# The first mixture of experts: rows of two pairs gathered by one selection, and the empty blocks moved to where the lanes meet

### Which function is being tuned?

```python
wts = (g_w[:, None] * e_p / jnp.sum(e_p, axis=-1, keepdims=True)).reshape(-1)
eid = (g_sel[:, None] * EXPERTS_PER_GROUP + e_i).reshape(-1)   # two of 32 experts for each token
...
def run(args):                                   # one block: rows of one expert
    tok, wt, e = args
    xb = h_pad[tok]                              # gather of the block's rows
    hid = jax.nn.silu(xb @ w_gate[e]) * (xb @ w_up[e])
    return (hid @ w_down[e]) * wt[:, None]
...
out = jnp.zeros((n_tok + 1, d), h.dtype).at[buf_tok].add(ys.reshape(cap, d))
```

### Which lines change?

A selection now holds 128 different columns, the rows of two pairs (four blocks). TensorE gathers one half of the width (c = 0) for the next two pairs in the first pair's step, and the other half (c = 1) in the second's, with one turn of four transposes in each. The loop runs over two pairs at a time, so the number of pairs is rounded up to an even one. Where blocks are left over, they used to be the last ones, which lane 1 takes first; now they are placed in the middle, where the lanes meet, with later blocks shifted behind them, and an empty block takes the expert of its neighbour. VectorE works out the blocks' experts (the plan) after the first selection and stands all five remaining low parts of the tokens ahead of the plan's end. The last pair's selection for the scatter is made from the kept columns, one pair earlier.

```diff
+        def quad(j, u):
+            return slice((2 * j + u) * SLOTS, (2 * j + u + 1) * SLOTS)
...
+                def rows_out(count, c, first=False):
+                    act.wait_ge(sems["xtok_mm"], 2 * count - 1 + c)
+                    act.activation(xtok[:, c * 512:c * 512 + 512], ps[:, tok_row_bank(l, c, first), :], ACT.Copy).then_inc(sems["xtok_ready"], 1)
...
-                        gathered(i + 2)
+                        rows_out(s + 2, j)
+                        if j == 1:
+                            turned_out(s + 2)
...
-                with act.Fori(0, pairs - 1) as i:
-                    pair(i, False)
+                with act.Fori(0, final) as s:
+                    pair(s, 0, False)
+                    pair(s, 1, False)
+                pair(final, 0, True)
...
-                def gather(count, first=False):
+                def gather(count, first=False, halves=(0, 1)):
                     pe.wait_ge(sems["sel_ready"], count)
-                    for c in range(2):
+                    for c in halves:
...
-                            ins = pe.matmul(ps[lane(u, h), 2 + w, 0:HALF], xg[:, k, lane(u, h)], weights[u][:, h * HALF:(h + 1) * HALF],
+                            ins = pe.matmul(ps[lane(u, h), 2 + w, 0:HALF], xg[:, k, lane(u, h) if j is None else quad(j, u)], weights[u][:, h * HALF:(h + 1) * HALF],
...
-                def pair(i):
-                    pe.wait_ge(sems["xg_ready"], i + 1)
...
-                    gather(i + 2)
+                def pair(s, j, last):
+                    i = 2 * s + j
+                    if j == 0:
+                        pe.wait_ge(sems["xg_ready"], s + 1)
+                    products(i, j, lambda: None)
+                    if not last:
+                        gather(s + 2, halves=(j,))
                     pe.wait_ge(sems["hid_ready"], i + 1)
                     turn_hid(4)
-                    turn(i + 2)
+                    if not last:
+                        turn(s + 2, (j,))
...
-                    block_ranks(cur, cc("rank"))
-                    half_blocks(cur)
+                    share_of(cur, 0.25, MAXB // 4)
+                    both, spare, end, shift = (halves[:, q:q + 1] for q in range(1, 5))
+                    dve.tensor_scalar(both, halves[:, 0:1], 2.0, None, ALU.mult)
+                    link(dve.scalar_tensor_tensor(spare, halves[:, 0:1], 4.0, cur[:, NE - 1:NE], ALU.mult, ALU.subtract))
+                    dve.tensor_scalar(shift, spare, float(SLOTS), None, ALU.mult)
...
+                    later = M1[:, 0, 0:2 * nt].rearrange("p (n k) -> p n k", k=2)
+                    link(dve.tensor_scalar(later, slotf[:, 0:nt, :], end, shift, ALU.is_ge, ALU.mult))
+                    link(dve.tensor_tensor(slotf[:, 0:nt, :], slotf[:, 0:nt, :], later, ALU.add))
                     build(0)
-                    for q in range(3, 6):
+                    past = rsc[:, 10, 0:1]
+                    link(dve.tensor_scalar(past, cc("rank"), both, 0.0, ALU.subtract, ALU.max))
+                    link(dve.tensor_scalar(past, past, spare, None, ALU.min))
+                    link(dve.tensor_tensor(past, cc("rank"), past, ALU.subtract))
+                    block_ranks(cur, past)
...
+                    for q in range(3, 8):
                         token_low(q)
                     dve.wait_ge(pos_mm, 2)
...
-                    token_low(6)
-                    token_low(7)
                     weights()
...
-                def pair(i):
-                    dve.wait_ge(sems["sel_ready"], i + 1)
-                    dve.wait_ge(sems["xtok_mm"], 2 * i + 2)
-                    build(2 * nt + 2 * nt * i)
+                def pair(s, j, last):
+                    i = 2 * s + j
+                    if j == 0 and not last:
+                        dve.wait_ge(sems["sel_ready"], s + 1)
+                        dve.wait_ge(sems["xtok_mm"], 2 * s + 2)
+                        build(2 * nt + 2 * nt * s)
```

More of the change, by code:

```diff
@@ L235, in hybrid_program @@
         blkf = sb("blkf", [1, MAXB + 2])
-        blki = sb("blki", [1, 2 * MAXB + 3], I32)
+        blki = sb("blki", [1, 2 * MAXB + 4], I32)
         NEW = MAXB + 2
+        FINAL = 2 * MAXB + 3
         fresh = E[0:1, 2560:2560 + MAXB + 1]
@@ L240, in hybrid_program @@
         own = E[0:1, 2688:2688 + MAXB]
-        halves = E[:, 2672:2674]
+        halves = E[:, 2672:2678]
         iota2 = E[:, 4608:4608 + PAIR]
         lane_step = E[:, 4736:4736 + PAIR]
+        iota_last = E[:, 4864:4864 + PAIR]
         qp = xT[:, 1, 0:4, :]
@@ L1126, in experts, with turned_out @@
                     token_high(q)
-                def gathered(count, first=False):
-                    for c in range(2):
-                        act.wait_ge(sems["xtok_mm"], 2 * count - 1 + c)
-                        act.activation(xtok[:, c * 512:c * 512 + 512], ps[:, tok_row_bank(l, c, first), :], ACT.Copy).then_inc(sems["xtok_ready"], 1)
+                def rows_out(count, c, first=False):
+                    act.wait_ge(sems["xtok_mm"], 2 * count - 1 + c)
+                    act.activation(xtok[:, c * 512:c * 512 + 512], ps[:, tok_row_bank(l, c, first), :], ACT.Copy).then_inc(sems["xtok_ready"], 1)
+                def turned_out(count):
                     act.wait_ge(sems["xg_mm"], count)
@@ L1133, in gathered @@
                     act.activation(xg, ps[:, at:at + 2, :].rearrange("p b (k s) -> p (b k) s", s=PAIR), ACT.Copy).then_inc(sems["xg_ready"], 1)
+                def gathered(count, first=False):
+                    for c in range(2):
+                        rows_out(count, c, first)
+                    turned_out(count)
                 gathered(1, True)
@@ L1161, in experts @@
                 pairs = act.value_load(blki[0:1, MAXB:MAXB + 1], min_val=NE // 2, max_val=MAXB // 2)
+                final = act.value_load(blki[0:1, FINAL:FINAL + 1], min_val=NE // 4 - 1, max_val=MAXB // 4 - 1)
                 act.sem_inc(sems["y_ready"], 1)
                 act.sem_inc(sems["y_stored"], 64)
-                def pair(i, last):
+                def pair(s, j, last):
+                    i = 2 * s + j
                     act.wait_ge(sems["gu_mm"], 2 * i + 3)
@@ L1819, in experts @@
                         tokens(q)
+                    for q in range(5, 8):
+                        tokens(q)
                     pe.wait_ge(m_ready, 2)
                     pe.matmul(ps[0:1, 2, 0:MAXB], rsc[:, 7, 0:1], ident[:, 0:MAXB], start=True, stop=True).then_inc(pos_mm, 1)
-                    for q in range(5, 8):
-                        tokens(q)
                 else:
@@ L1848, in gather, with turn @@
                         ins.then_inc(sems["xtok_mm"], 1)
[L1850 to L1855, removed]
+                def turn(count, halves=(0, 1)):
+                    for c in halves:
+                        pe.wait_ge(sems["xtok_ready"], 2 * count - 1 + c)
+                        for k in range(4 * c, 4 * c + 4):
+                            ins = pe.transpose(ps[:, turn_bank(l) + c, (k % 4) * PAIR:(k % 4 + 1) * PAIR], xtok[:, k * P:(k + 1) * P], ident)
+                    if c == 1:
+                        ins.then_inc(sems["xg_mm"], 1)
                 def keep_x(t):
@@ L1873, in experts, with inner @@
                     pairs = pe.value_load(blki[0:1, MAXB:MAXB + 1], min_val=NE // 2, max_val=MAXB // 2)
+                    final = pe.value_load(blki[0:1, FINAL:FINAL + 1], min_val=NE // 4 - 1, max_val=MAXB // 4 - 1)
                     pe.sem_inc(sems["gu_mm"], 2)
                 pe.sem_inc(sems["y_mm"], 1)
-                def inner(w, k, weights):
+                def inner(w, k, weights, j=None):
                     for u in range(2):
                         for h in range(2):
-                            ins = pe.matmul(ps[lane(u, h), 2 + w, 0:HALF], xg[:, k, lane(u, h)], weights[u][:, h * HALF:(h + 1) * HALF],
+                            ins = pe.matmul(ps[lane(u, h), 2 + w, 0:HALF], xg[:, k, lane(u, h) if j is None else quad(j, u)], weights[u][:, h * HALF:(h + 1) * HALF],
                                             start=k == 0, stop=k == KC - 1)
@@ L1960, in experts, with products @@
                     return
-                def pair(i):
-                    pe.wait_ge(sems["xg_ready"], i + 1)
+                def products(i, j, beside):
                     for w in range(2):
@@ L1968, in pair @@
                         for k in range(KC):
-                            ins = inner(w, k, [slab(2 * w + u, (KC, DE))[:, k, :] for u in range(2)])
+                            ins = inner(w, k, [slab(2 * w + u, (KC, DE))[:, k, :] for u in range(2)], j)
                         ins.then_inc(sems["gu_mm"], 1)
-                    gather(i + 2)
+                        if w == 0:
+                            beside()
+                def pair(s, j, last):
[5 more added lines that the diff above has]
+                        gather(s + 2, halves=(j,))
                     pe.wait_ge(sems["hid_ready"], i + 1)
```

(82 more changed lines are left out.)

### What does the profiler show before the change?

How to read it: one execution, slowest core, us unless ns; L and a number is a source line. 1 busy time by engine, 2 the same in 40 slices (tenths; PEclk the granted TensorE clock), 3 DMA queues, 4 the chain that set the end, 5 groups by cost and what they waited for, 6 DMA issues and landing times.

```text
span 2229.7 us, 39366 instructions
## 1 busy us (share of the span) xinstructions
PE 1954.6 (88%) x15912; PEld 1418.7 (64%) x15912; DVE 1082.2 (49%) x2053; ACT 603.7 (27%) x1241; POOL 13.3 (1%) x21
## 2 busy tenths in 40 slices
PE   7999998898968779898767677699999999999998
PEld 4744654554534447674434343388989888998997
DVE  5677541111211116742111111167888787787876
ACT  4436632222212224531001111124341012444001
POOL 0000000000000010000000000000000000000000
PEclk9999999998989999999888888899999999999999
DMA  8289249979799995249999999953344546235552
GB/s 352 76 347 428 94 160 403 419 308 418 311 429 429 422 422 231 114 151 405 428 428 429 429 429 428 426 212 114 114 175 185 189 176 253 93 123 199 188 189 96
DMA packets 51699, 625.55 MB, mean 281 GB/s; under 512 B 6928, under 2 KB 7952, under 8 KB 13456
## 3 DMA queue, kind: packets, MB, share of 16 engines
q1 hardware_dynamic: 45008, 611.30, 67.0%
q0 software_dynamic: 1792, 6.29, 0.9%
q10 hardware_dynamic: 4800, 6.56, 0.8%
HBM read 614.43 MB, written 9.70 MB: 280 GB/s over the span
## 4 chain that ended last, share of the span: by engine, by line
PE 58%; DMA 28%; DVE 10%; issue 2%; ACT 2%; SPq 1%; POOL 0%; ACTq 0%; POOLq 0%; DVEq 0%
DMA ring<-in_ex_gate 13%; DMA ring<-in_ex_up 11%; PE ps L1879 11%; PE ps L1407 6%; PE ps L1408 6%; PE ps L1409 6%; PE ps L2037 4%; PE ps L2038 4%; PE ps L2039 4%; PE ps L1846 2%; PE ps L1886 2%; DMA ring<-in_w_layer 2%; PE ps L1754 1%; PE ps L1430 1%; DVE w_lo L2928 1%
## 5 line engine op out<-in xcount | busy, mean ns | idle before, releaser
L1879 PE MATMUL ps<-ring,E 128*32 128x256 f32 x5312 | 365.2, 438 | 168.5 <-DMA ring<-in_ex_gate 97.7
L1879 PEld LDWEIGHTS ps<-ring,E 128*32 128x32 f32 x5312 | 210.6, 126 | 330.1 <-issue 264.9
L1409 PE MATMUL ps<-hn_hi,w_lo 128*128 128x256 f32 x928 | 262.5, 283 | 0.0
L1886 PE MATMUL ps<-ring,E 128*32 128x512 f32 x1344 | 166.0, 636 | 26.5 <-DMA ring<-in_ex_down 25.4
L1409 PEld LDWEIGHTS ps<-hn_hi,w_lo 128*128 128x128 f32 x928 | 177.8, 192 | 0.0
L2827 DVE TENSOR_TENSOR E<-E,ps 128x256 f32<-128x256 f32 x25 | 10.5, 421 | 313.9 <-PE ps L1879 313.9
L1130 ACT ACTIVATE hT<-ps 128x512 f32<-128x512 f32 x84 | 50.1, 597 | 358.2 <-PE ps L1846 358.2
L1407 PE MATMUL ps<-hn_hi,w_lo 128*128 128x256 f32 x480 | 138.3, 288 | 1.7 <-DVE w_lo L2928 1.7
L1408 PE MATMUL ps<-hn_lo,w_lo 128*128 128x256 f32 x480 | 135.7, 283 | 0.0
L2928 DVE TENSOR_TENSOR w_lo<-ring,w_hi 128x4096 fp32r<-128x4096 f32 x30 | 132.8, 4425 | 1.0
L1407 PE MATMUL ps<-hn_hi,w_hi 128*128 128x256 f32 x448 | 126.9, 283 | 0.0
(11 more groups left out here) (561 smaller groups left out, 3688.5 us busy)
## 6 DMA issues: line engine op xcount, KB each, us to landing
ring<-in_ex_up SPq DMA_DIRECT2D x64, 2048.0 KB, 18.8
ring<-in_ex_gate SPq DMA_DIRECT2D x62, 2048.0 KB, 17.4
ring<-in_ex_down SPq DMA_DIRECT2D x60, 2048.0 KB, 19.1
ring<-in_w_layer SPq DMA_DIRECT2D x56, 2048.0 KB, 8.5
ring<-in_w_static SPq DMA_DIRECT2D x33, 2048.0 KB, 15.1
ring<-in_ex_down SPq DMA_DIRECT2D x8, 1024.0 KB, 20.4
y_rows<-E ACTq DMA_DIRECT2D x100, 64.0 KB, 7.5
E<-in_w_layer SPq DMA_DIRECT2D x2, 2048.0 KB, 12.9
```

Of the source, the lines that this page charges most:

```text
L1409: return pe.matmul(out, lo, xhi, start=False, stop=last)
L1879: ins = pe.matmul(ps[lane(u, h), 2 + w, 0:HALF], xg[:, k, lane(u, h)], weights[u][:, h * HALF:(h + 1) * HALF], start=k == 0, stop=k == KC - 1)
L1886: ins = pe.matmul(ps[lane(u, c), bank, :], hid[:, m % 2, lane(u, m // 2)], slab(4 + u, (EC, D))[:, m, half_cols(c)], start=m == 0, stop=m ...
```

### What were the times without the change?

| | before |
|---|---|
| median of 3 runs | 2232.02 us (2228.52 to 2232.56) |
| profiled execution, its own time | 2231.42 us |
| its span | 2229.7 us |
| PE busy | 1954.6 us (88%) |
| DVE busy | 1082.2 us (49%) |
| ACT busy | 603.7 us (27%) |
| DMA moved | 625.55 MB, mean 281 GB/s |
| mean granted TensorE clock | 0.949 |
| chain of waits, by engine | PE 58%, DMA 28%, DVE 10% |
| on the chain: in_ex_gate and in_ex_up loads | 13% and 11% |
| on the chain: gate and up products (both mixtures, L1879) | 11% |
| on the chain: gather matmuls (both mixtures, L1846) | 2% |

### What was predicted before the run?

The first mixture was taken as mostly bound by expert loads at 429 GB/s, with three stretches bound by TensorE. Shorter gathers and a later first gather gave 2232.0 - 15.4 + 0.6 = 2217 us, range 2205 to 2226.

### What happened to the run time?

The edit saved 1.1% of the run time.

The changed kernel takes 2204.02 us as the median of four runs (2201.49 to 2212.89), the kernel before 2232.29 us (2228.52 to 2233.01, four runs). The ratio is 0.9888 with a 95% interval of 0.9868 to 0.9909: it is faster, by 25 us by the ratio. The profiled execution, at 2212.89 us with a span of 2211.2 us, is the slowest of the four; before, it was 2231.42 us with a span of 2229.7 us.

What follows compares the result with a forecast made beforehand.

Steps and rivals of the forecast that it cites:

- the placement of the empty block: First mixture: if blocks are odd, the empty block moves to the last pair, filling idle DMA time: up to 8 us more.
- the shorter gathers: First mixture's TensorE-bound stretches: eight matmuls per pair instead of sixteen, eight gathers on the chain, 8 x 1.93 = 15.4 us saved.
- the limit: A pair loading one expert, 6.3 MB, needs 14.7 us at 429 GB/s; taken as a risk, not a term.
- The cost of the later plan: Start of the first mixture: VectorE's block plan ahead of five token copies ends the first gather about 0.6 us later.
- The rival, a falling clock: Pairs with one load: TensorE gaps lower the clock, products grow about 3 us in eight pairs, 2240 us; slower given 0.03.

### Why was the prediction right, and where its terms were wrong?

The forecast was 2217 us with a range of 2205 to 2226; the changed kernel took 2204.0 us in the first comparison (0.9888 of before) and 2208.5 in the second (0.9894). The direction and the stage were right, and so was what makes the stage shorter: idle DMA time is removed from the stretches of the first mixture in which loads waited for TensorE. Idle DMA time between 312 and 600 us fell from 38.7 us to 14.8, and the layer behind the mixture starts 18.2 us earlier in a run whose span is 18.5 us shorter. But the larger part of the gain was ascribed to the wrong half of the change.

**The main cause is the placement of the empty block.** With it alone, and the old gathers, the kernel took 2216.5 us, 15.5 less than the kernel before beside it; with the shorter gathers (for two pairs at once) alone it took 2221.8, 10.2 less. There are 51 blocks for 26 pairs, so one block is empty. It used to come first in lane 1, so the second pair brought no new expert and DMA was idle; and later a pair with two new experts was followed by one with none. Moved to the middle, where the lanes meet, it makes every load of lane 1 come one pair earlier. With the placement alone, DMA share rose from 0.64 to 0.96 between 312 and 350 us and from 0.74 to 0.98 between 450 and 500, and the last pair loads one expert in place of two. The prediction named this, as a condition (if the number of blocks is odd) and as up to 8 us, by filling the idle time of the start alone and without a working for the 8. That is the mis-sized term: it measured 15.5. DMA was idle for 13.7 us between 312 and 350 us, and for another 13 between 450 and 500. The list of load issues before, with nothing between 437.62 and 471.18 us, would have shown that a shift by one pair also meets this second hole. Not all of it reached the end: at 590 us the kernel with the placement alone was 7.6 us and one expert load ahead (the same two gate loads at 590.38 us against 597.97), together 22 us by 14.7 us for a load, and at the stage's end 12.9 us were left.

**The shorter gathers were put at 15.4 us, eight gathers on the chain of waits times 1.93 us; alone they brought 10.2, the later start of the stage included.** The saving per TensorE-bound pair was sized well: pairs followed each other at 13.87 us in place of 15.70, 1.83 less. What failed is the count. The prediction named the limit, that a pair with one new expert needs 14.7 us of DMA, and then set it aside because DMA had idle time before. With the two-pair gathers alone, the chain held four whole gathers in place of eight: two pairs of the first stretch ran at 13.87 us and the third then waited 13.93 us for a load, so that three periods that took 47.1 us before took 46.2. In the changed kernel five pairs in a row with one new expert each took 76.9 us (420.86 to 497.77), 15.4 us each: that is 6.29 MB of weights and 0.26 MB of stored rows at the 426 GB/s of 450 to 500 us. Against the 15.7 us of a TensorE-bound pair before, such a pair has 0.3 us to give and not 1.93.

The Trainium skill (DMA: Bandwidth & Descriptors, section "Where 436 GB/s comes from") puts the ceiling of a core's 16 ports at 435 GB/s. The trace agrees: over 95 us of the kernel before DMA was busy throughout and moved 429 GB/s.

**The cost of the later plan was put at 0.6 us.** The prediction had the plan of the blocks ahead of the five remaining token copies on VectorE. Only its first part stands there; its end stands behind all five, where before it stood ahead of the last two. The first products started 3.0 us later (315.64 against 312.64), and the plan itself stood 3.3 us later. The first gather ended 2.8 us later (312.78 against 309.99), which the prediction put at 0.6. VectorE's last token copy accounts for 1.3 of that (310.70 against 309.43). The rest the prediction didn't see: in TensorE's queue the plan's small matmul now stands ahead of the gather and waited for VectorE 3.29 us, until 307.04; the granted clock between 297 and 312 us was 0.89 where it had been 1.00, and four gather matmuls took 1.77 and 1.91 us where they had taken 1.08 and 1.07. Behind the plan SyncE takes another 11.3 us to its first load (311.59 to 322.89, in the second profiled run of the changed kernel). With the whole plan put ahead of the token copies that load went out 3.3 us earlier, and the time was 2206.7 against 2208.5 us, which the spread covers. So no run shows what the late plan costs in the end.

**The rival, a falling clock, came once and not in eight pairs.** The prediction gave 2240 us for the case that shorter gathers leave gaps, the granted clock falls in pairs with one load, and the 7 us of products grow by 3 us in eight pairs. In the first profiled run of the changed kernel that happened in one pair: after a wait of 3.7 us for a load the 128 products at 333.42 us took 9.95 us in place of 6.91, and the granted clock between 333.4 and 343.4 us was 0.71. In the second profiled run the same products took 4.99 and 3.66 us, in two parts. Between 450 and 500 us, where most pairs with one load are now, the clock was 1.00 (0.93 before), and the 64 products on the chain took 3.69 to 3.71 us. The 3 us also do not follow from the 0.91 that the prediction gave for them: at 0.91, 7 us of products take 7.7. They are near what products took behind a wait for loads, before as after: seven times in each kernel 64 products on the chain took 5.1 to 6.6 us in place of 3.69, and this part did not change. Between 600 and 800 us the clock was 0.88, before 0.92, in pairs that wait for DMA at 420 GB/s anyhow. As these are means over stretches, the lower of TensorE's two levels (1.2 and 2.4 GHz) was granted for part of the time only.

The errors had opposite signs. Gathers and start together were put at 15.4 - 0.6 = 14.8 us and measured 10.2, 4.6 too much; the placement's 15.5 us were left out of the central value. 2217.2 + 4.6 - 15.5 is 2206 us. The first median, 2204.0, lies 1 us under the range, and 2232.0 times the ratio (2207) and the second median (2208.5) lie in it. It came so near because the range was stretched downward for an odd number of blocks, and by luck, as the two errors partly cancelled; not because the sum was right.

### What carries over to other kernels?

Where a stage alternates between being bound by loads and by an engine, list the load issues in order of time and look for holes: a hole is closed as well by moving a load one step earlier as by making the engine faster, and here the first was worth 15.5 us and the second 10.2. When an engine's step is shortened beside a stream, count the saving only down to the step's load time, and let that include the stores that share the DMA engines. Padding that must be somewhere can be worth moving from where a pipeline fills to where it ends, as the empty block was here.

### What did the runs show of the hardware?

SyncE took 11.3 us from the end of the plan to the first load that it issued (311.59 to 322.89 us), nearly all of it in reading registers and branching over loads that weren't needed; the three lines that read the plan hold 7.6 us of it. In the kernel with the placement alone it took about as long, from the plan's last copy at 306.90 to the issue at 318.03 us. A queue that decides at run time what to load can be late on its own account.

Behind a wait of 3.29 us ahead of TensorE's first gather its matmuls took 1.77 us for four in place of 1.08, at a mean granted clock of 0.89. With the plan put ahead of the token copies the wait was the same 3.29 us, but four gather matmuls took 1.13 us at a clock of 1.00, and the low clock came in the first products (8.70 us in place of 7.11). With the placement alone a wait of 2.42 us came earlier, until 298.91 us, and the two matmuls right behind it took 2.07 us in place of 1.02. So in each of these traces slow matmuls follow the wait, but not always at once, and no run here shows what sets the moment.

Two profiled runs of the same changed kernel reached the next layer at 837.72 and 831.05 us and still had spans of 2211.2 and 2209.4 us; the mixer of layer 2 took 97.5 us in the one and 101.4 in the other (to its matmuls at 935.24 and 932.40 us). Single traces of this kernel are good for orders and periods, not for differences of a few us.
